# Expert gates: one-hot rows by VectorE with two per-partition operands, three of eight plain rows by ScalarE

## The chip, the cores and the metric

One Trainium2 chip, one core. The metric is the device time of one execution in microseconds.

## What is computed

Two transformer-like blocks over 256 tokens of width 2048. The change touches one step of the first, the retrieval of single-neuron experts:

```python
v1, i1 = lax.top_k(s1, PEER_TOPK)            # 8 heads, 16 of 128 keys, for two halves
v2, i2 = lax.top_k(s2, PEER_TOPK)
...
top_s, pos = lax.top_k(cand, PEER_TOPK)
idx = jnp.take_along_axis(cand_idx, pos, axis=-1)      # expert = i1 * 128 + i2
gate = jax.nn.softmax(top_s, axis=-1)
...
w = gb * jax.nn.gelu(act, approximate=False)           # act: the expert's dot product with the token
return jnp.einsum('tk,tkd->td', w, v_sel)
```

Each token selects 8 x 16 = 128 experts out of 16384. The kernel doesn't gather them. It computes the activations of all 16384 experts, multiplies them by a gate that is zero for experts not selected, and multiplies the result by all of `expert_up`.

## The kernel before

Weights stream from HBM in tiles of 128x2048 (a ring of four slots, filled by SP's queue). For each tile ScalarE makes the high part (`hi_split`), VectorE, at times GpSimd, the low part (`lo_split`), and TensorE does three products per 128x128 block (`dense`). The phases follow one another in a fixed order: u, v, mix, gate, glu, attno, wout, wq, down0, up0, down1, up1, and then the second block. Each engine has its own instruction stream, and semaphores order them.

Between down0 and up0 lies the gate stage. By then three tables stand in SBUF, one column per token, with the token's 128 selected experts on the partitions: `kt[:, 0]` (first key index), `kt[:, 1]` (second key index) and `gp` (gate). For one token the dense gate is a 128x128 matrix over (second key, first key): the product of a one-hot matrix of the second keys with a one-hot matrix of the first keys in which each row carries its gate, summed over the 128 selections. That is one fp32 matmul per token, which the trace shows as two records.

The 256 tokens go in 32 groups of 8. Per group, with buffers in pairs (`n % 2`):

- VectorE, `onehots(n)` (from line 1582): two comparisons over 8 x 128 elements with `iota`, `oh1` from the first keys (semaphore `oh1_ready`) and, after a wait that the matmuls of group n-2 are done (`gate_mm`), `oh2` from the second keys (`oh2_ready`). Line 1592.
- ScalarE, `gates_weigh(n)` (line 744): eight activations of 128 elements, `gw` = `oh1` times the token's column of `gp`, a per-partition operand. Line 750.
- TensorE, `gates_pe(n)` (line 2224): waits for `oh2_ready` and `gw_ready`, then eight matmuls into two of eight PSUM banks. Line 2233.
- VectorE, `scale(n-2)` (line 1594): multiplies half of the gates of group n-2 into the activations `ab`. Line 1598.
- ScalarE, `gates_stage(n-2)` (line 757): after that `scale` copies the other half from PSUM to `stage` (line 763), and `gates_store(n-3)` sends a staged block to DRAM (line 771). It is read back in down1.

Groups 0 to 3 are written out, groups 4 to 31 run in a loop of 7 passes of 4 groups, where the token's column is addressed through a register. up0 (`up_pe`, line 2252) starts on TensorE when all 32 groups are scaled and staged. The three tables are copied from PSUM on VectorE before the stage (lines 1576, 1578). SP's queue and GpSimd have no part in the stage.

Of the kernel before, what the change touches and what calls it, by code (L numbers as in the profile page):

```python
# [16 lines left out]
F32 = mybir.dt.float32  # L17
F32R = mybir.dt.float32r
U32 = mybir.dt.uint32
ALU = mybir.AluOpType  # L20
ACT = mybir.ActivationFunctionType
AX = mybir.AxisListType.X

P = 128
# [13 lines left out]
TURN = 6.283185  # L38
MAGIC = 12582912.0
NEG = -1e30  # L40
REALIGN = 129
LOWEST = -3.4e38

# [150 lines left out]
def build(nc, stream, vecs, consts, x_in, ctx_in, ssm_b, ssm_c, subkeys, out):  # L194
    es = ExitStack()
    with es:
# [4 lines left out]
        def place(name, shape, dt, off):  # L201
            n = int(np.prod(shape[1:])) * 4
            assert base + off + n <= top, (name, off + n, top - base)
            mem[name] = nc.alloc_sbuf_tensor_at(name, shape, dt, offset=base + off)
            return mem[name]

        K = 1024
# [6 lines left out]
        o = (64 * K + NVEC * 4 + NCONST * 4 + 31) // 32 * 32  # L214
# [59 lines left out]
        kt = place("kt", [P, 2, T], F32, TA)  # L274
        gp = place("gp", [P, T], F32, TA + 2 * K)
# [10 lines left out]
        eq = place("eq", [P, 2, TOPK, TOPK], F32, TA + 9 * K)  # L286
        idle = 1 - N0["up0"] % 2
        oh2 = place("oh2", [P, 2, 8, P], F32, 32 * K + idle * 8 * K)
        oh1 = place("oh1", [P, 2, 8, P], F32, 48 * K + idle * 8 * K)
        gw = place("gw", [P, 2, 8, P], F32, TA + 4 * K)  # L290
        stage = place("stage", [P, 2, 8, 8, 8], F32, TA + 12 * K)
        stage_end = place("stage_end", [P, 8, 8, 8], F32, TA + 8 * K)
# [72 lines left out]
        def C(name, a=0, b=None):  # L365
            s, n = CONST[name]
            return cst[:, s + a:s + (n if b is None else b)]
# [8 lines left out]
        def S(name):  # L376
            if name not in sems:
                sems[name] = es.enter_context(nc.semaphore(name))
            return sems[name]
# [91 lines left out]
        def tokens(n, i, s, a=0, m=8):  # L471

            return slice(8 * n + a, 8 * n + a + m) if i is None else bass.ds(i * 8 * s + 8 * n + a, m)
# [30 lines left out]
        def _(act):  # L504
# [134 lines left out]
            for j in range(12):  # L639
                t = Tile("gate", j)  # L640
# [24 lines left out]
            for h in range(HEADS):  # L665
                t = Tile("glu", h)
# [44 lines left out]
            for j in range(16):  # L711
                t = Tile("wq", j)
# [16 lines left out]
            with act.Fori(0, SELECT, 1) as i:  # L729
                for j in range(4):  # L730
                    t = Tile("down0", j, i, 4)
# [5 lines left out]
            with act.Fori(0, 16 - SELECT, 1) as i:  # L737
                for j in range(4):
                    t = Tile("down0", j, i, 4, skip=4 * SELECT)
# [1 line left out]
                    down_act(t, i * 4 + (j + 4 * SELECT))  # L741
            act.sem_inc(S("sel_acts"), 1)

            def gates_weigh(n, i=None, s=0):

                g = of_group(n, i, s)
                act.wait_ge(S("oh1_ready"), g(1))
                act.wait_ge(S("gate_mm"), g(1))
                for t in range(8):
                    m = act.activation(gw[:, n % 2, t], oh1[:, n % 2, t], ACT.Copy, scale=gp[:, tokens(n, i, s, t, 1)])  # L750
                m.then_inc(S("gw_ready"), 1)

            def staged(n):

# [19 lines left out]

            act.wait_ge(S("keys_ready"), 2)
            for n in range(4):
                gates_weigh(n)
            gates_stage(0)
            gates_stage(1)
            gates_store(0)  # L780
            with act.Fori(0, 7, 1) as i:
                for n in range(4, 8):
                    gates_weigh(n, i, 4)
                    gates_stage(n - 2, i, 4)
                    gates_store(n - 3, i, 4)
            for n in range(30, 32):
# [11 lines left out]
            for k in range(8):  # L798
                for j in range(8):
                    t = Tile("down1", 8 * k + j)  # L800
# [13 lines left out]
            for p in range(8):  # L814
                for k in (2 * p, 2 * p + 1):
                    m = act.activation(xc[:, k], xc[:, k], ACT.Identity, bias=md(0, 0, k, 1), scale=md(0, 1, k, 1))
# [46 lines left out]
            for j in range(8):  # L863
                t = Tile("agate", j)
# [20 lines left out]
            for x, (kind, hh) in enumerate(LATENT):  # L885
                t = Tile("mla", x)
# [188 lines left out]
            for h in range(HEADS):  # L1075
                for b in range(2):
                    act.wait_ge(S("h1max_ready"), 2 * h + b + 1)
                    act.activation(xt(2 * b, 2), bank(4 + b).rearrange("p (a t) -> p a t", a=2), ACT.Exp,
                                   bias=st[:, b:b + 1], accum_out=st[:, 4 + b:5 + b]).then_inc(S("h1exp_done"), 1)
# [97 lines left out]
        def _(dve):  # L1177
# [103 lines left out]
            for j in range(8):  # L1281
                t = Tile("u", j)
# [28 lines left out]
            for tt in range(2):  # L1311
                t = Tile("v", tt)
# [114 lines left out]
            for h in range(HEADS):  # L1427
                t = Tile("glu", h)
# [12 lines left out]
                for b in range(2):  # L1441
                    m = dve.tensor_scalar(sco[:, b], sco[:, b], st[:, 10 + b:11 + b], None, ALU.mult)
                m.then_inc(S("prb_ready"), 1)
                lo_split(dve, t.next(), 0)
                if h % 2:
# [6 lines left out]
                    g = gates[:, 16 + h - 1:16 + h + 1]  # L1452
# [14 lines left out]
            for j in range(KC):  # L1467
                t = Tile("attno", j)
# [12 lines left out]
            for j in range(KC):  # L1481
                t = Tile("wout", j)
# [99 lines left out]
            def onehots(n, i=None, s=0):  # L1582

                g = of_group(n, i, s)
                if i is not None or n >= 2:
                    dve.wait_ge(S("gw_ready"), g(-1))
                for o, f, ready in ((oh1, 0, S("oh1_ready")), (oh2, 1, S("oh2_ready"))):
                    if f:
                        dve.wait_ge(S("gate_mm"), g(1))
                    key = kt[:, f, tokens(n, i, s)].unsqueeze(2).to_broadcast([P, 8, P])  # L1590
                    io = C("iota").unsqueeze(1).to_broadcast([P, 8, P])
                    dve.tensor_tensor(o[:, n % 2], key, io, ALU.is_equal).then_inc(ready, 1)

            def scale(n, i=None, s=0):

# [59 lines left out]
            for k in range(16):  # L1655
                for j in range(4):
                    t = Tile("down1", 4 * k + j)
# [346 lines left out]
        def _(pe):  # L2004
# [219 lines left out]
            def gates_pe(n, i=None, s=0):  # L2224

                g = of_group(n, i, s)
                if i is not None or n >= 4:
                    pe.wait_ge(S("gates_in"), g(-3))
                    pe.wait_ge(S("g_staged"), g(-3))
                for ready in ("oh2_ready", "gw_ready"):  # L2230
                    pe.wait_ge(S(ready), g(1))
                for t in range(8):
                    m = pe.matmul(gate_banks(n)[:, t], oh2[:, n % 2, t], gw[:, n % 2, t], start=True, stop=True)  # L2233
                m.then_inc(S("gate_mm"), 1)
# [412 lines left out]
```

## Time and profile before

| | |
|---|---|
| median of 3 timed runs | 3958.54 us (3949.42, 3958.74, 3958.54) |
| profiled execution | 3950.52 us, span 3948.7 us |
| mean granted TensorE clock | 0.987 |
| TensorE matmul busy | 96% |
| VectorE, ScalarE, GpSimd busy | 58%, 45%, 19% |
| chain that ended last | TensorE 87%, VectorE 5%, ScalarE 3% |

The profile is of one execution; times in it are in microseconds from the start of the span. An instruction's duration reaches from its start to the end of its writes, and the next one on the same engine may start before that end. Idle time before an instruction is put down to what released it. A row of the timeline merges equal instructions that follow one another: the time is that of all of them together. The granted clock is the share of 2.4 GHz that TensorE got; 0.5 is 1.2 GHz. DVE is VectorE, ACT ScalarE, PE TensorE, PEld its weight loads, POOL GpSimd; a name with q is the engine's sequencer.

### The profile page before, as it was taken

Reading aid. Unit: us, or ns where it says so; the run is one execution under the profiler, and the core shown is the slowest. Engines: PE = TensorE matmul, PEld = TensorE weight load, DVE = VectorE, ACT = ScalarE, POOL = GpSimd, SP = SyncE. Lnnn points to the kernel's source line nnn. Section 1 sums busy time; section 2 is a strip of 40 time slices with the busy share of each in tenths; the row PEclk is TensorE's granted clock in tenths of the full one; section 3 lists DMA queues with packets and bytes.
Section 4 is the critical chain, followed back from the end, with each engine's and each line's share of the span. In section 5 each row is a group of like instructions: output and inputs, shape, how many; then the busy total and the mean of one; then the engine's idle time right before and its main releaser. Section 6 shows DMA issues by size and latency. Waiting matters only on the chain.

```text
span 3948.7 us, 74703 instructions
## 1 busy us (share of the span) xinstructions
PE 3779.4 (96%) x30988; PEld 3553.6 (90%) x30988; DVE 2271.5 (58%) x3296; ACT 1758.4 (45%) x2536; POOL 767.9 (19%) x443
## 2 busy tenths in 40 slices
PE   7999999999999979999999999999999999899997
PEld 6776679899999969999999999999799999889887
DVE  5877767534777595555555555532433334657556
ACT  4446666544455584333444344422222223243674
POOL 4888751144200000000000000000000002113223
PEclk9999999999999999999999999999999999999999
DMA  5898853454555535555556555523522223224333
GB/s 213 333 361 342 332 206 139 161 187 167 182 195 195 189 98 183 194 195 208 216 216 213 202 191 192 191 86 107 168 96 98 96 88 137 86 75 150 118 104 132
DMA packets 142749, 695.19 MB, mean 176 GB/s; under 512 B 44384, under 2 KB 54752, under 8 KB 62816
## 3 DMA queue, kind: packets, MB, share of 16 engines
q1 hardware_dynamic: 89952, 641.77, 45.1%
q10 hardware_dynamic: 52608, 50.74, 3.9%
q8 instruction: 138, 2.26, 0.2%
q14 instruction: 51, 0.42, 0.0%
HBM read 672.54 MB, written 19.92 MB: 175 GB/s over the span
## 4 chain that ended last, share of the span: by engine, by line
PE 87%; DVE 5%; ACT 3%; DMA 2%; issue 1%; POOL 1%; ACTq 1%; DVEq 0%; SPq 0%; POOLq 0%
PE banks L433 56%; PE banks L2252 17%; PE banks L2060 2%; PE banks L2322 1%; PE banks L2083 1%; PE banks L2158 1%; PE banks L2425 1%; PE banks L2032 1%; PE banks L2491 1%; PE banks L2466 1%; ACT gw L750 1%; ACT w_hi L397 1%; PE banks L2341 1%; DVE w_lo L405 1%; POOL w_lo L405 0%
## 5 line engine op out<-in xcount | busy, mean ns | idle before, releaser
L433 PE MATMUL banks<-h_hi,w_hi 128*128 128x256 f32 x6432 | 1639.4, 282 | 53.2 <-DVE h_lo L1243 13.9
L433 PE MATMUL banks<-h_hi,w_lo 128*128 128x256 f32 x6432 | 1614.9, 278 | 0.0
L433 PE MATMUL banks<-h_lo,w_hi 128*128 128x256 f32 x6432 | 1614.6, 278 | 0.0
L397 ACT CAST w_hi<-ring 128x1024 fp32r<-128x1024 f32 x986 | 984.8, 1048 | 1017.7 <-PE banks L433 430.8
L405 DVE TENSOR_TENSOR w_lo<-ring,w_hi 128x1024 fp32r<-128x1024 f32 x784 | 946.3, 1240 | 517.6 <-ACT w_hi L397 513.5
L433 PEld LDWEIGHTS banks<-h_hi,w_hi 128*128 128x128 f32 x6432 | 1140.1, 189 | 102.2 <-issue 78.3
L433 PEld LDWEIGHTS banks<-h_hi,w_lo 128*128 128x128 f32 x6432 | 1137.7, 189 | 1.2 <-issue 0.2
L433 PEld LDWEIGHTS banks<-h_lo,w_hi 128*128 128x128 f32 x6432 | 1138.0, 189 | 0.0
L405 POOL TENSOR_TENSOR w_lo<-ring,w_hi 128x1024 fp32r<-128x1024 f32 x202 | 506.5, 2517 | 1624.5 <-ACT w_hi L397 1624.5
L2252 PE MATMUL banks<-wp_hi,w_hi 128*128 128x256 f32 x2048 | 567.1, 277 | 5.4 <-DVE wp_lo L1625 5.1
L2252 PE MATMUL banks<-wp_hi,w_lo 128*128 128x256 f32 x2048 | 566.6, 277 | 0.0
L2252 PE MATMUL banks<-wp_lo,w_hi 128*128 128x256 f32 x2048 | 566.5, 277 | 0.0
L2252 PEld LDWEIGHTS banks<-wp_hi,w_hi 128*128 128x128 f32 x2048 | 385.2, 188 | 6.0 <-DVE ab L1664 3.6
L2252 PEld LDWEIGHTS banks<-wp_lo,w_hi 128*128 128x128 f32 x2048 | 385.4, 188 | 0.0
L2252 PEld LDWEIGHTS banks<-wp_hi,w_lo 128*128 128x128 f32 x2048 | 385.2, 188 | 0.0
L1160 POOL TENSOR_TENSOR h_lo<-xc,h_hi 128x512 fp32r<-128x512 f32 x8 | 10.3, 1288 | 1450.9 <-ACT h_hi L819 1450.9
L722 ACT ACTIVATE ab<-banks 128x256 f32 (+1 forms) x128 | 49.1, 384 | 337.1 <-PE banks L433 336.9
L1623 DVE TENSOR_SCALAR wp_hi<-ab 128x256 fp32r (+1 forms) x128 | 37.6, 294 | 262.0 <-PE banks L2252 261.9
L2233 PE MATMUL banks<-gw,oh 128*128 128x128 f32 x512 | 66.1, 284 | 30.8 <-ACT gw L750 30.8
L2233 PEld LDWEIGHTS banks<-gw,oh 128*128 128x128 f32 x512 | 61.1, 196 | 35.8 <-issue 34.1
L1328 DVE TENSOR_TENSOR td<-banks,rot 128x512 f32<-128x512 f32 x64 | 43.6, 681 | 77.4 <-PE banks L2032 62.7
L1846 DVE SCALAR_TENSOR_TENSOR XX<-banks,mods,XX 128x256 f32<-128x256 f32 x48 | 21.7, 480 | 111.7 <-PE banks L433 105.8
(388 smaller groups left out, 4239.5 us busy)
## 6 DMA issues: line engine op xcount, KB each, us to landing
ring<-in_stream_dram SPq DMA_DIRECT2D x555, 1024.0 KB, 4.8
spare<-in_stream_dram SPq DMA_DIRECT2D x30, 1024.0 KB, 7.7
cst<-in_stream_dram SPq DMA_DIRECT2D x23, 1024.0 KB, 7.7
g_in<-g_out ACTq DMA_DIRECT2D x8, 1024.0 KB, 6.5
g_out<-stage ACTq DMA_DIRECT2D x31, 256.0 KB, 2.6
heads_d<-stg ACTq DMA_DIRECT2D x4, 1024.0 KB, 8.4
hb<-heads_d ACTq DMA_DIRECT2D x8, 512.0 KB, 3.9
X<-in_x_in_dram SPq DMA_DIRECT2D x2, 1024.0 KB, 6.8
```

The costliest lines, as they stand in the source:

```text
L397: act.copy(w_hi[:, t.par, s], weights(t.slot)[:, s]).then_inc(hi_done, 1)
L405: eng.tensor_tensor(w_lo[:, t.par, s], weights(t.slot)[:, s], w_hi[:, t.par, s].bitcast(F32), ALU.subtract).then_inc(lo_done[h], 1)
L433: m = pe.matmul(bank(b, e - a, a), w[:, t.par, k], x(k)[:, a:e], start=first and a == 0, stop=last and e == n, skip_group_check=e - a < n)
L722: act.activation(ab[:, row], bank(t.bank(), T), ACT.Gelu).then_inc(acc_free[t.bank()], 1)
L750: m = act.activation(gw[:, n % 2, t], oh1[:, n % 2, t], ACT.Copy, scale=gp[:, tokens(n, i, s, t, 1)])
L1328: dve.tensor_tensor(td[:], src, r[:, 0:1].to_broadcast([P, 2, T]), ALU.mult)
L2032: m = pe.matmul(bank(4 + (u + w) % 2, T, f * T), b_st[s_, c0 % 2, d, f], qku[s_, 20 + c0], start=True, stop=True)
L2060: m = pe.matmul(banks[32 * j:32 * j + 32, 7, :], csp[:, 4 * (q % 4) + j, a:a + 32], weights(t.slot)[:, 4 * j:4 * j + 4], start=(q % 64 == ...
L2083: m = pe.matmul(banks[32 * j:32 * j + 32, 6, 0:T], c_out[:, c0 % 2, v + w, sel], pq[(u + w) % 3][:, f, z], start=(v < 4 and n == 0), stop= ...
L2158: m = pe.matmul(bank(t.bank(), T, half * T), w[:, t.par, 2 * k + half], x[:, k], start=(k + n == 0), stop=(k == 7 and n == 2))
L2233: m = pe.matmul(gate_banks(n)[:, t], oh2[:, n % 2, t], gw[:, n % 2, t], start=True, stop=True)
L2252: m = pe.matmul(bank(k // 2, T, k % 2 * T), w[:, t.par, k], x[:, j % 2], start=(first and j == 0 and n == 0 and k % 2 == 0), stop=False, s ...
```

## The change

`oh1` goes. VectorE makes `gw` itself, in one instruction per token with two per-partition operands: compare `iota` with the token's first key, multiply by its gate. It makes five of the eight rows of `oh2` with one tensor_scalar each. ScalarE no longer weighs; it makes the other three rows of `oh2` in two steps, the distance |key - iota| into `away`, and Relu(1 - distance), which is 1 where they are equal and 0 elsewhere. Each engine signals once per group (`hot_dve`, `hot_act`), and both wait for the matmuls of group n-2 before they begin a group.

```diff
@@ place
-        oh1 = place("oh1", [P, 2, 8, P], F32, 48 * K + idle * 8 * K)
+        away = place("away", [P, ACT_HOTS, P], F32, 48 * K + idle * 8 * K)      (ACT_HOTS = 3)
@@ ScalarE
-            def gates_weigh(n, i=None, s=0):
+            def gates_hot(n, i=None, s=0):
                 g = of_group(n, i, s)
-                act.wait_ge(S("oh1_ready"), g(1))
                 act.wait_ge(S("gate_mm"), g(1))
-                for t in range(8):
-                    m = act.activation(gw[:, n % 2, t], oh1[:, n % 2, t], ACT.Copy, scale=gp[:, tokens(n, i, s, t, 1)])
-                m.then_inc(S("gw_ready"), 1)
+                if i is not None or n:
+                    act.wait_ge(S("hot_act"), g(0))
+                for a in range(ACT_HOTS):
+                    m = act.activation(away[:, a], C("iota"), ACT.Abs, bias=kt[:, 1, tokens(n, i, s, 8 - ACT_HOTS + a, 1)],
+                                       scale=-1.0)
+                m.then_inc(S("away_ready"), 1)
+                act.wait_ge(S("away_ready"), g(1))
+                for a in range(ACT_HOTS):
+                    m = act.activation(oh2[:, n % 2, 8 - ACT_HOTS + a], away[:, a], ACT.Relu, bias=C("ones", 0, 1), scale=-1.0)
+                m.then_inc(S("hot_act"), 1)
@@ VectorE
             def onehots(n, i=None, s=0):
                 g = of_group(n, i, s)
-                if i is not None or n >= 2:
-                    dve.wait_ge(S("gw_ready"), g(-1))
-                for o, f, ready in ((oh1, 0, S("oh1_ready")), (oh2, 1, S("oh2_ready"))):
-                    if f:
-                        dve.wait_ge(S("gate_mm"), g(1))
-                    key = kt[:, f, tokens(n, i, s)].unsqueeze(2).to_broadcast([P, 8, P])
-                    io = C("iota").unsqueeze(1).to_broadcast([P, 8, P])
-                    dve.tensor_tensor(o[:, n % 2], key, io, ALU.is_equal).then_inc(ready, 1)
+                dve.wait_ge(S("gate_mm"), g(1))
+                for t in range(8):
+                    tok = tokens(n, i, s, t, 1)
+                    if t < 8 - ACT_HOTS:
+                        dve.tensor_scalar(oh2[:, n % 2, t], C("iota"), kt[:, 1, tok], None, ALU.is_equal)
+                    m = dve.tensor_scalar(gw[:, n % 2, t], C("iota"), kt[:, 0, tok], gp[:, tok], ALU.is_equal, ALU.mult)
+                m.then_inc(S("hot_dve"), 1)
@@ TensorE
-                for ready in ("oh2_ready", "gw_ready"):
+                for ready in ("hot_dve", "hot_act"):
                     pe.wait_ge(S(ready), g(1))
```

## Rows read from the trace of the kernel before

**Rows 1.** The page, its line on the engines' busy time.
```profile
PE 3779.4 (96%) x30988; PEld 3553.6 (90%) x30988; DVE 2271.5 (58%) x3296; ACT 1758.4 (45%) x2536; POOL 767.9 (19%) x443
```

**Rows 2.** Stretch: us, busy PE, PEld, DVE, ACT, POOL, clock, DMA share, GB/s.
```profile
1440.00:1460.00 20.00, 14.44 (x117) 13.31 (x117) 20.00 (x22) 20.00 (x65) 0.00 (x0) 1.00 0.35 93
```

**Rows 3.** Groups by line and shape, 1388 to 1490 us.
```profile
L750 ACT ACTIVATE gw<-oh,gp 128x128 f32<-128x128 f32 x256 | 78.2, 395 | 3.9 <-PE banks L2233 1.3 <-DVE oh L1592 1.3 <-ACT stage L763 0.7
...
L1592 DVE TENSOR_TENSOR oh<-kt,cst 128x1024 f32<-128x1024 f32 x64 | 75.6, 1217 | 4.0 <-PE banks L2233 2.7 <-PE banks L433 1.3
...
L1598 DVE TENSOR_TENSOR ab<-ab,banks 128x512 f32 x28 | 19.0, 678 | 0.0
```

**Rows 4.** Timeline of the steady stage: start us, us, engine, line, instructions [idle before].
```profile
1472.71 2.35 DVE L1592 TENSOR_TENSOR oh<-kt,cst 128x1024 f32<-128x1024 f32 x2
...
1474.08 2.15 ACT L750 ACTIVATE gw<-oh,gp 128x128 f32<-128x128 f32 x7
...
1474.98 0.68 DVE L1598 TENSOR_TENSOR ab<-ab,banks 128x512 f32 x1
...
1475.57 2.35 DVE L1592 TENSOR_TENSOR oh<-kt,cst 128x1024 f32<-128x1024 f32 x2
...
1476.43 0.57 ACT L763 ACTIVATE stage<-banks 128x512 f32<-128x512 f32 x1
...
1476.92 1.28 ACT L750 ACTIVATE gw<-oh,gp 128x128 f32<-128x128 f32 x4
```

**Rows 5.** Timeline, the first comparisons and the first gate matmuls.
```profile
1390.42 5.76 DVE L1592 TENSOR_TENSOR oh<-kt,cst 128x1024 f32<-128x1024 f32 x5 [1.30 <-PE banks L433]
...
1394.32 5.44 PE L2233 MATMUL banks<-gw,oh 128*128 128x128 f32 x32 [3.93 <-ACT gw L750]
```

**Rows 6.** Timeline, the last gate matmuls and the last `scale`.
```profile
1485.25 2.02 PE L2233 MATMUL banks<-gw,oh 128*128 128x128 f32 x16 [0.84 <-ACT gw L750]
1487.31 0.69 DVE L1598 TENSOR_TENSOR ab<-ab,banks 128x512 f32<-128x512 f32 x1 [2.18 <-PE banks L2233]
```

**Rows 7.** ScalarE groups by line and shape, whole span.
```profile
L558 ACT ACTIVATE rot<-aph,vec 128x256 f32<-128x256 f32 x64 | 31.6, 494 | 0.0
...
L555 ACT ACTIVATE aph<-xph 128x256 f32<-128x256 f32 x64 | 26.4, 412 | 24.3 <-POOL xph L1126 24.3
...
L1016 ACT ACTIVATE hmr<-XX,mods 128x256 f32<-128x256 f32 x32 | 17.5, 593 | 5.7 <-DVE XX L1894 5.4
...
L819 ACT CAST h_hi<-xc 128x512 fp32r<-128x512 f32 x8 | 5.0, 622 | 0.3
```

**Rows 8.** Timeline of ScalarE in the mix phase.
```profile
235.97 0.42 ACT L595 ACTIVATE qku<-us 128x256 f32<-128x256 f32 x1
...
238.45 0.41 ACT L555 ACTIVATE aph<-xph 128x256 f32<-128x256 f32 x1
...
238.88 1.28 ACT L556 ACT_TABLE_LOAD   x1
```

**Rows 9.** VectorE tensor_scalar groups by line and shape, whole span.
```profile
L1623 DVE TENSOR_SCALAR wp_hi<-ab 128x256 fp32r x120 | 35.3, 294 | 250.0 <-PE banks L2252 250.0
...
L1990 DVE TENSOR_SCALAR XX<-XX,small 128x512 f32<-128x512 f32 x32 | 14.1, 484 | 0.6
...
L1442 DVE TENSOR_SCALAR sco<-sco,small 128x256 f32<-128x256 f32 x32 | 9.9, 351 | 0.6
...
L1203 DVE TENSOR_SCALAR s5w<-s5w 128x64 f32<-128x64 f32 x1 | 0.2, 194 | 0.0
```

**Rows 10.** Timeline of VectorE, the pair of line 1442.
```profile
649.39 0.62 DVE L1442 TENSOR_SCALAR sco<-sco,small 128x256 f32<-128x256 f32 x2
```

**Rows 11.** Sources L1592 and L750: sequencer rows, ns min/median/max, first and last start.
```profile
L1592 DVEq FUSED_REGOPS  x56: 57/57/93, 1400.3 to 1481.6; - x56
...
L750 ACTq FUSED_REGOPS  x224: 46/46/80, 1404.4 to 1483.3; - x112
```

**Rows 12.** A stretch early in the stage, columns as in rows 2.
```profile
1406.00:1408.00 2.00, 0.88 (x8) 0.91 (x9) 2.00 (x3) 1.57 (x5) 0.00 (x0) 1.00 0.03 7
```

More of the change, by code:

```diff
@@ L40 @@
 NEG = -1e30
+ACT_HOTS = 3
 REALIGN = 129
@@ L288, in build @@
         oh2 = place("oh2", [P, 2, 8, P], F32, 32 * K + idle * 8 * K)
-        oh1 = place("oh1", [P, 2, 8, P], F32, 48 * K + idle * 8 * K)
+        away = place("away", [P, ACT_HOTS, P], F32, 48 * K + idle * 8 * K)
         gw = place("gw", [P, 2, 8, P], F32, TA + 4 * K)
@@ L776, in _ @@
             for n in range(4):
-                gates_weigh(n)
+                gates_hot(n)
             gates_stage(0)
@@ L782, in _ @@
                 for n in range(4, 8):
-                    gates_weigh(n, i, 4)
+                    gates_hot(n, i, 4)
                     gates_stage(n - 2, i, 4)
```

## Prediction

> **What bounds the kernel now.** I read the page first: TensorE is busy for nearly the whole span, VectorE and ScalarE for about half of it [rows 1]. So a change to VectorE or ScalarE work counts only where TensorE waits for it. The view of stretches shows one such place, the gate stage between the end of phase down0 and the start of up0: in its steady part VectorE is busy 20.00 of 20 us, ScalarE 20.00 of 20, TensorE 14.44 [rows 2]. No other stretch is touched by the diff. The stage handles 32 groups of 8 tokens, and its groups by line and shape are 64 comparisons of 1217 ns (two per group), 256 scalings of 395 ns (eight per group) and the `scale` products of 678 ns [rows 3]. The timeline gives the cost in place, which is the start of an instruction to the start of the next one and is less than its duration. VectorE repeats after 1475.57 - 1472.71 = 2.86 us: two comparisons take 1474.98 - 1472.71 = 2.27, `scale` takes 0.59. So an instruction overlaps the next one by about 0.08 us (1.217 against 2.27 / 2). ScalarE has eight scalings at (2.15 - 0.39) / 6 = 0.294 and a `stage` read that takes 1476.92 - 1476.43 = 0.49, together 2.84 [rows 4]. Both engines set the pace at once, with TensorE's 2.02 us per group [rows 6] below them. From the first comparison at 1390.42 to the last `scale` at 1487.31 the stage costs 96.9 us, and the matmuls of up0 start right after it [rows 5, 6]. This is on the path: TensorE has no other work here.
>
> **ScalarE's part.** Eight scalings go (8 x 0.294 = 2.35 us per group). Three Abs and three Relu come, 128 elements each with one per-partition operand (the bias), as the scaling had one (the scale). By duration that is the same kind: with no such operand a 128x256 instruction takes 412 ns, with one 494, with two 593 [rows 7], so one operand costs 0.08 to 0.10 whichever it is. Six at 0.294 make 1.76. The Relus wait for the last Abs of their own group. The nearest row for such a self-wait is the cast behind its own engine's semaphore, with 0.3 us of idle time over 8, so 0.04 each [rows 7]. That, and the lost overlap of 0.09, make 0.13. With `stage` the group costs 1.76 + 0.13 + 0.49 = 2.38 against 2.84. The DMA issue of `gates_store` remains and lies beside the activations as before. Does Abs or Relu want another table? In the mix phase a Gelu at 235.97 is followed by an Abs at 238.45 with no load between; the load of 1.28 comes only for the Sin after it [rows 8]. down0 ends with Gelu, so Abs is free here. Relu stands in no row. Its bound is 0 to 2 loads in each of the 7 loop passes, 2.57 us, and the slack of ScalarE in four groups (below, 4 x 1.3 us) would cover most of that; I take 0.
>
> **VectorE's part.** Two comparisons over 1024 elements go, 2.27 us per group. Thirteen tensor_scalar instructions over 128 elements come: five plain ones with one per-partition operand, eight weighted ones with two. The nearest rows are tensor_scalar with one such operand: 128x256 in 351 ns, 128x512 in 484, against 294 for 128x256 with none [rows 9]. The slope is (484 - 351) / 256 = 0.52 ns per element, half the 1.04 of a tensor_tensor, so this kind runs two elements a cycle when source and destination lie in SBUF, as here. A pair of the 128x256 ones lasts 0.62 in all, so the second starts 0.62 - 0.351 = 0.27 after the first; no wait stands between them [rows 10]. With 128 elements less (0.067) one of ours takes 0.20. The same pair is the proof that the operand's cost does not vanish in the overlap: its fixed part is 0.27 - 0.133 = 0.14, twice that of the comparison (1.135 - 1.067 = 0.07). That a second arithmetic operation costs nothing is seen at 128x64, 194 ns with two operations in one instruction [rows 9], on the slope from 294.
> What a second per-partition operand costs on VectorE no row shows. Below: nothing, as both could be fetched together. Above: as much as the first, 351 - 294 = 0.057, rounded to 0.06. I take the upper end, by the nearest case, ScalarE, where the second adds 0.10 after the first added 0.08 [rows 7]. So the weighted one is 0.26.
> Per group: 5 x 0.20 + 8 x 0.26 = 3.08 us in place of 2.27; with `scale` the period is 3.67 in place of 2.86. With a free second operand it is 13 x 0.20 = 2.60, period 3.19. Neither is below ScalarE's 2.38 nor TensorE's 2.02: VectorE alone becomes the bound, and what ScalarE is relieved of is worth nothing. The break-even lies at an average of (96.9 - 18.3 - 2.25) / 32 / 13 = 0.184 per instruction (18.3 and 2.25: the sum, below).
>
> **Waits.** VectorE's wait for `gw_ready` goes. Its wait for `gate_mm` moves ahead of all 13 instructions; what is queued behind it is the whole group and the following `scale`. It asks that the matmuls two groups earlier be finished; they end some 2.1 us after VectorE leaves that group, with a `scale` and 3.08 us of the next group in between, so it is met. ScalarE gets the same wait, and one for its own Relus of the group before, which `stage` separates. TensorE waits for both engines; ScalarE, which starts its `stage` read when `scale` ends (0.09 after VectorE's next group began), has its Relus done 0.49 + 1.76 + 0.13 + 0.1 = 2.5 later, VectorE its 13 after 3.08, so VectorE comes last. GpSimd and SP have nothing here.
>
> **The sum.** VectorE starts at 1390.42 as before. 32 x 3.08 = 98.6, 31 x 0.59 = 18.3, then the overlap's 0.09, 0.1 to TensorE and 2.06 of matmuls (1487.31 - 1485.25 [rows 6]): the last `scale` starts at 1509.5, against 1487.31. That is +22.2 us. With the free second operand 32 x 2.60 = 83.2 gives 1494.2, +6.9. The profiled execution took 3950.5, so 3972.7 by its own time. The four executions shown (3949.4, 3950.5, 3958.5, 3958.7) have a mean of 3954.3, and the median of the timed three is 4.2 above that; I put the shift on the mean: 3976.5.
>
> **Rivals.**
> 1. *Both per-partition operands cost nothing* when small instructions follow one another. Then each takes 0.27 - 0.067 - 0.057 = 0.145; 13 make 1.88, the period is 2.47, about ScalarE's 2.38, and the stage ends at 1390.42 + 60.2 + 18.3 + 2.25 = 1471.1: -16.2 us, 3938. It decides the sign: below an average of 0.184 the kernel gets faster. Against it speaks the 0.62 of the pair [rows 10]; for it only that the pair is short. The Trainium skill's "VectorE: DVE Perf Modes" (The TRN2 errata) gives 58 + elements / speed-up cycles for an SBUF op, which would be an estimate of 0.127 us here, with no term for such an operand; by it the sum would be of this rival's sign, and the pair's row disagrees.
> 2. *The second operand is free*: +6.9, 3961, which a measurement can't tell from no change.
> 3. *Heavier still.* A comparison that runs at one element a cycle adds 0.067 x 13 x 32 = 28 us: +50. Or VectorE's sequencer becomes the limit: in the loop it spends 57 ns on the address of each comparison [rows 11], hidden below 1.2 us of work today; 21 such operands per group, each in series, are 1.2 us and +33 over 28 groups: +56. On ScalarE 46 ns hides below 0.294 [rows 11], which speaks against it, but VectorE's instructions are shorter. 4004 to 4010.
> 4. *TensorE's clock falls.* Today it idles 3.93 us before the first group and takes 5.44 us for the first two instead of 2 x 2.02 [rows 5, 6]: the first runs at 1.2 GHz. With 3.67 per group it would idle 1.6 each time. From 1406 to 1408 it was busy 0.88 of 2 us, less than it would be then, and the granted clock was 1.00 [rows 12], so 2.4 GHz should hold. At 1.2 GHz the groups would still fit in 3.67; only the last one and the start of up0 would cost, 2 to 4 us more.
> 5. *Nothing moves*, because some wait that I don't see paces the stage: VectorE's busy 20.00 of 20 leaves no room for one.
>
> **How the numbers follow.** Forecast as worked out 0.44; rival 2 0.22; rival 1 0.14; rival 3 0.14; the rest 0.06. A measurement of this kernel can tell about 0.3%, 12 us, from no change. Slower than that are the forecast, less a part of its spread that stays under 12 us, and rival 3: 0.57. Rival 2, that part and the rest: 0.28. Faster: rival 1 and a little of what lies between it and rival 2: 0.15. The range reaches from between rivals 1 and 2 (3943) to the heavy cases (4004) and leaves out most of rival 1 and half of rival 3.
>
> **What would show it.** In the changed profile: tensor_scalar rows on VectorE of about 285 ns (plain) and 345 ns (weighted), 416 of them in all, thirteen in about 3.2 us by the timeline; ScalarE idle 1.3 us per group, waiting for VectorE's `scale`; TensorE released by VectorE and not by ScalarE; the stage 119 us long; the same number of table loads. Plain and weighted with equal durations would mean rival 2; pairs less than 0.18 apart, rival 1. The prediction is wrong if the stage is shorter than 97 us.

## The result, and the profile after

The changed kernel takes 3978.7 us (median of 12 runs, 3970.7 to 3987.5), the kernel before 3958.6 in 12 runs on the same chip: ratio 1.0047, 95% interval 1.0033 to 1.0061. It is slower by 20 us; 3976.5 was forecast. The profiled execution took 3982.3 (span 3980.5) against 3950.5 (span 3948.7), 31.8 more.

The page of after, its line on busy time (answers to [rows 1]):

```profile
PE 3790.2 (95%) x30988; PEld 3563.7 (90%) x30988; DVE 2298.5 (58%) x3648; ACT 1749.1 (44%) x2472; POOL 767.6 (19%) x443
```

VectorE has 27 us more to do, ScalarE 9 us less; TensorE is busy 10.8 us longer with the same instructions. The stage by groups (answers to [rows 3]; the columns are count, busy us and mean ns, then the idle time before them with its releasers):

```profile
L1597 DVE TENSOR_SCALAR gw<-cst,kt,gp 128x128 f32<-128x128 f32 x256 | 77.8, 332 | 0.0
L2239 PE MATMUL banks<-gw,oh 128*128 128x128 f32 x512 | 69.2, 292 | 48.0 <-DVE gw L1597 35.3 <-ACT oh L757 12.7
...
L1596 DVE TENSOR_SCALAR oh<-cst,kt 128x128 f32<-128x128 f32 x160 | 43.6, 272 | 1.9 <-PE banks L434 1.3 <-PE banks L2239 0.6
L752 ACT ACTIVATE away<-cst,kt 128x128 f32<-128x128 f32 x96 | 31.5, 391 | 11.0 <-ACT stage L770 8.5 <-PE banks L2239 2.2
...
L1604 DVE TENSOR_TENSOR ab<-ab,banks 128x512 f32 x28 | 18.8, 671 | 0.0
L770 ACT ACTIVATE stage<-banks 128x512 f32<-128x512 f32 x31 | 18.5, 597 | 25.3 <-DVE ab L1604 23.1 <-DMA g_out<-stage 2.2
```

VectorE's three groups have 0.0 to 1.9 us of idle time before them in some 117 us. ScalarE waits 23.1 us for VectorE's `scale`, TensorE 48.0 us, most of it for VectorE. The steady stage by the timeline (answers to [rows 4]; start us, us, engine, line, instructions, idle before):

```profile
1454.79 0.28 DVE L1596 TENSOR_SCALAR oh<-cst,kt 128x128 f32<-128x128 f32 x1
1454.99 0.34 DVE L1597 TENSOR_SCALAR gw<-cst,kt,gp 128x128 f32<-128x128 f32 x1
1454.99 0.60 ACT L770 ACTIVATE stage<-banks 128x512 f32<-128x512 f32 x1 [0.57 <-DVE ab L1604]
1455.22 0.38 ACTq L778 DMA_DIRECT2D g_out<-stage  x1
1455.24 0.28 DVE L1596 TENSOR_SCALAR oh<-cst,kt 128x128 f32<-128x128 f32 x1
...
1455.87 0.98 ACT L752 ACTIVATE away<-cst,kt 128x128 f32<-128x128 f32 x3 [0.28 <-ACT stage L770]
...
1456.89 0.98 ACT L757 ACTIVATE oh<-away,cst 128x128 f32<-128x128 f32 x3
1457.83 0.67 DVE L1604 TENSOR_TENSOR ab<-ab,banks 128x512 f32 x1
...
1458.02 2.02 PE L2239 MATMUL banks<-gw,oh 128*128 128x128 f32 x16 [1.43 <-DVE gw L1597]
1458.43 0.27 DVE L1596 TENSOR_SCALAR oh<-cst,kt 128x128 f32<-128x128 f32 x1
```

A plain row is followed after 0.20 us (1454.79 to 1454.99), a weighted one after 0.25 (1454.99 to 1455.24). The 13 take 1457.83 - 1454.79 = 3.04, `scale` 0.60, the period is 3.64 (in the mean of the steady groups 3.03, 0.60 and 3.63; a plain row 0.196, a weighted one 0.256). The end of the stage (answers to [rows 6]):

```profile
1509.49 0.38 ACTq L778 DMA_DIRECT2D g_out<-stage  x1
1510.86 0.69 DVE L1604 TENSOR_TENSOR ab<-ab,banks 128x512 f32<-128x512 f32 x1 [0.95 <-PE banks L2239]
...
1512.14 0.60 ACT L770 ACTIVATE stage<-banks 128x512 f32<-128x512 f32 x1 [2.19 <-DMA g_out<-stage]
...
1512.64 0.59 ACT L770 ACTIVATE stage_end<-banks 128x512 f32<-128x512 f32 x1
...
1513.33 0.55 PE L2258 MATMUL banks<-wp_hi,w_hi 128*128 128x256 f32 x1 [2.50 <-ACT stage_end L770]
```

The same place in the kernel before:

```profile
1488.03 0.60 ACT L763 ACTIVATE stage_end<-banks 128x512 f32<-128x512 f32 x1 [0.26 <-DVE ab L1598]
...
1488.93 0.36 PE L2252 MATMUL banks<-wp_hi,w_hi 128*128 128x256 f32 x1 [1.66 <-DVE wp_lo L1625]
```

From the first comparison at 1393.62 to the last `scale` at 1510.86 the stage takes 117.2 us, 20.3 more than before. This agrees with the 20.1 between the medians. Of the 31.8 between the two profiled executions, 20.3 are the stage, 3.2 its later start (nothing ahead of it was changed), 2.4 lie between the last `scale` and up0 at full clock (0.85 of waiting and 1.5 of slow matmuls, below), and the rest lies in phases that the change doesn't touch. Executions of one kernel spread over some 20 us, so below the stage's length in each trace is the sharper measure. For every kernel it runs from VectorE's first instruction of `onehots` to the start of the last `scale`; e8 and e10 to e12 have two copies on VectorE ahead of that, 0.9 us in e8 and 0.6 in the others, which it leaves out.

TensorE's clock (stretch; busy time of PE, PEld, DVE, ACT, POOL; granted clock, DMA share, GB/s; answers to [rows 2, 12]):

```profile
1442.00:1444.00 2.00, 1.03 (x5) 0.77 (x5) 2.00 (x8) 1.32 (x5) 0.00 (x0) 0.50 0.34 92
...
1460.00:1480.00 20.00, 10.50 (x83) 9.56 (x83) 20.00 (x78) 14.14 (x40) 0.00 (x0) 1.00 0.28 75
1514.00:1516.00 2.00, 2.00 (x11) 2.00 (x11) 0.00 (x0) 0.00 (x0) 0.00 (x0) 0.50 0.87 219
```

Half busy, TensorE mostly keeps 2.4 GHz (1460 to 1480), but it got 1.2 in the first groups, as in the kernel before, from 1442 to 1448, and at the start of up0 until 1516.6.

### The profile page after: what moved, and what is told of

Read it like the earlier page. It is cut to its first block, busy times and chain, and to the rows that moved or that the text cites. A ratio compares the mean times of both kernels' runs of the same rounds, so it can differ in the third digit from the quotient of the medians.

```text
span 3980.5 us, 75139 instructions
## 1 busy us (share of the span) xinstructions
PE 3790.2 (95%) x30988; PEld 3563.7 (90%) x30988; DVE 2298.5 (58%) x3648; ACT 1749.1 (44%) x2472; POOL 767.6 (19%) x443
## 4 chain that ended last, share of the span: by engine, by line
PE 86%; DVE 7%; ACT 2%; DMA 2%; issue 1%; POOL 1%; DVEq 0%; ACTq 0%; SPq 0%; POOLq 0%
PE banks L434 55%; PE banks L2258 17%; PE banks L2066 2%; PE banks L2328 1%; PE banks L2164 1%; PE banks L2089 1%; PE banks L2431 1%; DVE gw L1597 1%; PE banks L2038 1%; PE banks L2497 1%; PE banks L2472 1%; ACT w_hi L398 1%; DVE oh L1596 1%; DVE rq L1395 1%; PE banks L2347 1%
```

## The experiments

In this table the stage is as measured, the other columns are of VectorE: what the one-hots of a group cost by the timeline, and what it waited in all for gate matmuls. Work and waits together give the stage: 32 groups, 31 `scale` of 0.60 (18.6 us), and the waits. For after: 32 x 3.03 + 18.6 + 1.5 = 117.1. All come out within 1 us, but for e2, e8 and e10, where VectorE waits over 20 times and loses the overlap of neighbours each time (some 2 us in all). The stage repeated within 0.2 us where its work was the same (after and e3); the total times of e1 to e6b and of e9 are of one execution each, and little rests on them.

| kernel | one-hots of a group, us | waits, us | stage, us |
|---|---|---|---|
| before | 2.27 | 5.0 | 96.9 |
| after | 3.03 | 1.5 | 117.2 |
| e1: gate a constant | 2.55 | 2.6 | 102.8 |
| e2: no per-partition operand | 1.77 | 15.8 | 93.1 |
| e3: column known in advance | 3.03 | 1.7 | 117.4 |
| e4: four rows by ScalarE | 2.83 | 3.1 | 112.6 |
| e9: e4, store issued earlier | 2.83 | 2.2 | 111.7 |
| e6b: no row by ScalarE | 3.62 | 1.5 | 135.9 |
| e5: plain rows in one instruction | 2.79 | 1.2 | 108.9 |
| e8: two-byte oh1, key innermost | 2.00 | 28.0 | 113.1 |
| e10: two-byte oh1 in pairs | 1.93 | 12.0 | 94.2 |
| e11: e10, store issued earlier | 1.93 | 4.9 | 85.6 |
| e12: e11, six rows by ScalarE | 2.12 | 1.9 | 88.5 |

**What a per-partition operand costs VectorE: e1 and e2.** e1 takes the second one away, e2 both; the results of e1 and e2 lack the gates.

```diff
-  m = dve.tensor_scalar(gw[...], C("iota"), kt[:, 0, tok], gp[:, tok], ALU.is_equal, ALU.mult)
+  m = dve.tensor_scalar(gw[...], C("iota"), kt[:, 0, tok], 1.0, ALU.is_equal, ALU.mult)      # e1
+  m = dve.tensor_scalar(gw[...], C("iota"), 3.0, 1.0, ALU.is_equal, ALU.mult)                # e2
+  dve.tensor_scalar(oh2[...], C("iota"), 3.0, None, ALU.is_equal)                            # e2
```

> The weighted rows on VectorE keep both arithmetic operations, but multiply by the constant 1.0 in place of the token's gate, so that one per-partition operand is left of two; the gates are left out of the result. In the changed kernel the weighted instruction takes 0.254 us in place, the plain one 0.20, the stage from the first VectorE comparison to the last scale 117.2 us. Theory A, the second per-partition operand is what costs 0.054: each of the 13 takes 0.20, the group 3.2 in place of 3.63, the stage 103 us. Theory B, it is the second arithmetic operation that costs: nothing changes, 117.

> All 13 VectorE instructions of a group compare with the constant 3.0 and, where weighted, multiply by 1.0: no per-partition operand at all. The result is left wrong in all gates. Theory A, each such operand costs about 0.055: 0.14 to 0.15 per instruction, VectorE 2.5 per group; then ScalarE's chain (stage read, Abs, self-wait, Relu: 2.4 to 3.0 in the changed kernel's timeline) comes last, and the stage takes 81 to 92 us, less than the 96.9 of the kernel before. Theory B, a small VectorE instruction has a floor of 0.20 whatever its operands: 103. Theory C, neither operand matters: 117.

The groups of e1, and its timeline:

```profile
L1597 DVE TENSOR_SCALAR gw<-cst,kt 128x128 f32<-128x128 f32 x256 | 63.6, 280 | 0.0
...
L1596 DVE TENSOR_SCALAR oh<-cst,kt 128x128 f32<-128x128 f32 x160 | 44.8, 280 | 2.5 <-PE banks L434 1.3 <-PE banks L2239 1.2
```
```profile
1460.28 0.28 DVE L1597 TENSOR_SCALAR gw<-cst,kt 128x128 f32<-128x128 f32 x1
1460.47 0.28 DVE L1596 TENSOR_SCALAR oh<-cst,kt 128x128 f32<-128x128 f32 x1
1460.67 0.28 DVE L1597 TENSOR_SCALAR gw<-cst,kt 128x128 f32<-128x128 f32 x1
```

With the gate a constant the weighted row lasts exactly as long as the plain one (280 ns) though it still does two arithmetic operations, and the starts are 0.196 apart. The stage is 102.8 against 103 expected, the total 3967.0 with 3953.5 for before on the same chip. The groups of e2, and its timeline:

```profile
L2239 PE MATMUL banks<-gw,oh 128*128 128x128 f32 x512 | 65.9, 283 | 27.2 <-ACT oh L757 27.1
...
L1597 DVE TENSOR_SCALAR gw<-cst 128x128 f32<-128x128 f32 x256 | 47.9, 218 | 0.0
L1596 DVE TENSOR_SCALAR oh<-cst 128x128 f32<-128x128 f32 x160 | 35.2, 220 | 14.6 <-PE banks L2239 13.3 <-PE banks L434 1.3
```
```profile
1460.71 0.22 DVE L1596 TENSOR_SCALAR oh<-cst 128x128 f32<-128x128 f32 x1
1460.85 0.22 DVE L1597 TENSOR_SCALAR gw<-cst 128x128 f32<-128x128 f32 x1
1460.98 0.22 DVE L1596 TENSOR_SCALAR oh<-cst 128x128 f32<-128x128 f32 x1
```

Now the starts are 0.136 apart. So 0.136, 0.196 and 0.256 us for none, one and two (the expectations have 0.197 and 0.254 for the last two): each per-partition operand costs 0.06 on VectorE, and none is hidden by the overlap. These are costs at 128 elements. No run has the same comparison at another length, so that an operand costs a fixed time, and not a slower rate, is argued from the two equal steps and from the slope in [rows 9], which is of a multiplication. With 0.136 VectorE is no longer the bound: it waits 13.3 us for the matmuls ahead of its plain rows, and these wait for ScalarE's rows. In the loop the groups come 2.81 apart in the mean (a pass of four takes 2.83, 2.75, 3.2 and 2.5), the stage is 93.1, just above the 81 to 92 expected, and the total 3953.1. ScalarE's chain thus costs 2.8 a group, not the 2.38 of the prediction.

**Whether VectorE's sequencer sets the pace: e3.** The tokens' columns are addressed without the loop's register (`tokens(n, None, s, t, 1)`), so the gates of the later tokens are missing from the result.

> In the loop VectorE takes the token's columns at fixed addresses (those of the first pass) and not through a register, so that its sequencer has no address to work out; ScalarE is as before. The gates of the later tokens are left wrong. Theory A, the sequencer works beside the engine: the stage stays at 117 us within 0.5. Rival, the sequencer's 69 ns per instruction is part of the pace: 28 groups x 13 x up to 0.07, down to 92 us.

The stage takes 117.4. The address work, 69 ns in the sequencer (the source L1597 of after, ns min/median/max), is hidden behind 0.20 to 0.26 of work:

```profile
L1597 DVEq FUSED_REGOPS  x224: 69/69/75, 1405.8 to 1505.7; - x112
```

**How much ScalarE can take: e6b, e4, e9.** e6b undoes ScalarE's part (all 16 rows by VectorE), e4 gives it a fourth row (`ACT_HOTS = 4`), e9 is e4 with, in the loop, `gates_store(n - 3)` ahead of `gates_stage(n - 2)`.

> ScalarE's part of the change is undone: VectorE makes all eight plain rows besides the eight weighted ones, ScalarE only stages. VectorE's theory: 8 x 0.198 + 8 x 0.254 + 0.60 = 4.22 us per group, the stage 117.2 + 32 x 0.594 = 136 us; it would show that VectorE's own new work is the whole loss and that ScalarE's three rows take 19 us off it. Rival, ScalarE's two steps with their self-wait are part of the loss: less than 136. TensorE idles 2.2 us per group here; a stretch with granted clock 0.50 is likelier than before.

> ScalarE makes four of the eight plain rows in place of three, VectorE four in place of five. Theory A, VectorE alone sets the pace: one instruction of 0.20 less per group, 117.2 - 6.5 = 110.8 us for the stage, still more than the 96.9 of the kernel before. Rival, ScalarE's chain is nearly as long (TensorE waited for it in 7 of 31 groups): it grows by 0.59 per group to 3.0 to 3.6, TensorE waits mostly for ScalarE, and the stage takes 112 to 116 us.

> As the run with four rows on ScalarE (stage 112.6 us), with one thing moved: in the loop ScalarE issues the DMA of gates_store before it waits for VectorE's scale and stages, not after. Theory: ScalarE's sequencer, having waited for scale, has nothing queued ahead, so that the 0.38 us of the DMA issue stands between stage and the first Abs (0.80 from the start of stage to the start of Abs, where 0.49 to 0.57 would do); moved ahead it hides under the Relus, ScalarE's chain gets 0.2 to 0.3 shorter, and VectorE alone sets the pace: 110.8 us. Rival, the gap behind stage is not the DMA's but the waits': 112.6 again.

e6b: 135.9 and 3999.5 us, as expected: three plain rows are worth 32 x 3 x 0.20 = 19 us. e4: 112.6, in the range of the rival. The groups of e4:

```profile
L2239 PE MATMUL banks<-gw,oh 128*128 128x128 f32 x512 | 67.8, 288 | 44.8 <-ACT oh L757 41.2 <-DVE gw L1597 3.6
```

TensorE is now released by ScalarE nearly every time. But that isn't the bound: VectorE's `scale` starts at 1461.18 and 1464.61, 3.43 apart, and 2.83 + 0.60 = 3.43 is its own work. The 1.8 us more than 110.8 (after's 117.2 less 32 plain rows) lie at the two ends, where VectorE waits 3.1 us in place of 1.5, for the first matmuls and for the last. e9 moved what it should: ScalarE's first Abs comes 0.50 after the start of the `stage` read (1439.60 to 1440.10) in place of 0.81 in e4 (1455.10 to 1455.91). In the stage it brought 0.9 us of the 1.8 expected, and TensorE still waits 43.1 us for ScalarE. So a releaser in the list says who came last, not who sets the pace; the period does.

**The other way to make the plain rows: e5.** One tensor_tensor over 5 x 128 elements in place of five tensor_scalar.

```diff
+  h = 8 - ACT_HOTS
+  dve.tensor_tensor(oh2[:, n % 2, 0:h], kt[:, 1, tokens(n, i, s, 0, h)].unsqueeze(2).to_broadcast([P, h, P]),
+                    C("iota").unsqueeze(1).to_broadcast([P, h, P]), ALU.is_equal)
-      if t < 8 - ACT_HOTS:
-          dve.tensor_scalar(oh2[:, n % 2, t], C("iota"), kt[:, 1, tok], None, ALU.is_equal)
```

> The five plain rows on VectorE are made by one tensor_tensor comparison over 5 x 128 elements, as in the kernel before, instead of five tensor_scalar instructions; the rest is the changed kernel. By the rows of both kernels one comparison costs 0.07 + 640 / 0.96 ns = 0.74 us in place, the five 5 x 0.198 = 0.99 (five one-operand instructions measured 0.197 apart). My theory, that splitting is what costs (the fixed part is paid per instruction): 0.25 less per group, 8.0 us less than 117.2, so 109.2 for the stage. Rival, ScalarE's chain of 2.8 per group is next and takes part of it: 110 to 112.

It takes 809 ns, 0.735 in place, where the five take 1.0; the stage is 108.9 against 109.2 expected, the total 3975.0. At 128 elements the fixed cost and the operand eat more than the double rate brings: a plain row costs 0.147 in the broadcast comparison and 0.196 alone.

**A version built on what was found: e8, e10, e11, e12.** Start from the kernel before and make VectorE's first comparison cheap instead of ScalarE's scalings: keys and iota in two bytes (integers up to 127 are exact), `oh1` too, so that the comparison may run at two elements a cycle. VectorE makes one weighted row itself, ScalarE scales seven. e8 lays the key out innermost, so that ScalarE reads every eighth element.

```diff
+  key = key8[:, tokens(n, i, s)].unsqueeze(1).to_broadcast([P, P, 8])      # all bf16
+  dve.tensor_tensor(oh1[:, n % 2], key, iota8[:], ALU.is_equal)
-  for t in range(8):
-      m = act.activation(gw[:, n % 2, t], oh1[:, n % 2, t], ...)
+  for t in range(7):
+      m = act.activation(gw[:, n % 2, t], oh1[:, n % 2, :, t], ...)        # and row 7 by VectorE, as in after
```

> A version of the kernel before, not of the changed one. The one-hot rows of the first keys, which only ScalarE reads, are made in bf16 (keys and iota are integers up to 127, exact), from a copy of iota laid out 8 times with the tokens innermost, so that every operand of the comparison is 16 bits wide with step 1; VectorE makes one of the eight weighted rows directly (0.25), ScalarE the other seven. If such a comparison runs at two elements a cycle: VectorE 0.07 + 0.53 + 0.25 + 1.135 + 0.60 = 2.59 us per group, ScalarE 7 x 0.294 + 0.49 = 2.55, against 2.86 and 2.84: the stage 96.9 - 8.5 + 1.5 (two copies at its start) = 90 us, the kernel 7 us faster, 0.2%. Rivals: the comparison stays at one element a cycle (VectorE 3.12, the stage 107 us, 10 us slower); or ScalarE reads every eighth bf16 element at a lower rate and becomes the bound.

```profile
L753 ACT ACTIVATE gw<-oh,gp 128x128 f32<-128x128 bf16 x224 | 97.0, 542 | 3.2 <-PE banks L2242 1.3 <-DVE oh L1594 1.2 <-ACT stage L766 0.7
...
L1594 DVE TENSOR_TENSOR oh<-key,iota 128x1024 bf16<-128x1024 bf16 x32 | 21.9, 683 | 0.1
```

The comparison fell from 1217 to 683 ns, as hoped. But ScalarE's scaling rose from 395 to 542 ns, 0.416 from start to start, and ScalarE became the bound: 7 x 0.416 + 0.49 = 3.40 is the period. (The 0.435 of the next expectation is a fourth of the 1.75 that four scalings last, which counts the tail of the last one.) The stage is 113.1, the ratio 1.0035 (1.0023 to 1.0047). Was it the two bytes or the distance between elements? e10 holds `oh1` contiguous, and splits off an innermost pair for VectorE: `rearrange("p (k b) -> p k b", b=2)` for iota and output, and the key stored twice.

> As the half-width run, but the bf16 one-hot rows lie contiguous per token, as in the kernel before. To keep step 1 in every operand of the comparison each key stands twice side by side and the innermost dimension is a pair. The half-width run's comparison took 0.61 us in place for 1024 elements, so two a cycle, but ScalarE took 0.435 per scaling (1.75 / 4) where it reads every eighth element, against 0.294: 31 groups x 7 x 0.14 us, which made ScalarE the bound at 3.4 per group. Theory A, it is the stride that costs ScalarE: with contiguous rows 0.294 again, ScalarE 7 x 0.294 + 0.49 = 2.55, VectorE 0.54 (7 rows) + 0.26 + 1.14 + 0.60 = 2.54; the stage 96.9 - 0.3 x 32 + 0.75 = 88 us, the kernel 8 to 9 us (0.2%) faster than before. Theory B, reading bf16 costs it: 3.4 again, 113 us. Rival C, a pair as innermost dimension loses the two elements a cycle: VectorE 3.0, the stage about 102 us.

```profile
L753 ACT ACTIVATE gw<-oh,gp 128x128 f32<-128x128 bf16 x224 | 68.7, 389 | 8.7 <-issue 3.4 <-PE banks L2244 1.7 <-DVE oh L1595 1.3
...
L1595 DVE TENSOR_TENSOR oh<-key,iota_h 128x896 bf16<-128x896 bf16 x32 | 19.8, 617 | 0.0
```

It was the distance: 389 ns, 0.292 from start to start. VectorE keeps the fast comparison (617 ns for 896 elements). Yet the stage is 94.2 and not 88, and the time equal to before (0.9998, 0.9988 to 1.0008). The timeline of e10 shows what was missing:

```profile
1442.01 0.57 ACT L766 ACTIVATE stage<-banks 128x512 f32<-128x512 f32 x1
1442.14 0.38 ACTq L774 DMA_DIRECT2D g_out<-stage  x1
...
1443.13 2.15 ACT L753 ACTIVATE gw<-oh,gp 128x128 f32<-128x128 bf16 x7 [0.54 <-issue]
...
1444.95 0.38 ACTq L774 DMA_DIRECT2D g_out<-stage  x1
1445.18 0.57 ACT L766 ACTIVATE stage<-banks 128x512 f32<-128x512 f32 x1
...
1445.66 2.14 ACT L753 ACTIVATE gw<-oh,gp 128x128 f32<-128x128 bf16 x7
```

The three times in a loop pass that the store's issue comes after `stage` has begun, the scalings start 1.12 (1442.01 to 1443.13), 0.74 and 0.69 behind it; where it came before, 0.48 (1445.18 to 1445.66), as in [rows 4]. The mean of the four gaps is 0.76, and 7 x 0.294 + 0.76 = 2.82 is the mean period of e10, (1454.36 - 1443.13) / 4 = 2.81. So ScalarE bound it. e11 swaps the two calls in the loop, as e9 did; e12 moves one more row to VectorE.

```diff
-                    gates_stage(n - 2, i, 4)
                     gates_store(n - 3, i, 4)
+                    gates_stage(n - 2, i, 4)
```

> The kernel of e10 (two-byte oh1 with an innermost pair, seven rows scaled by ScalarE, one made by VectorE), and in the loop gates_store(n-3) is issued before gates_stage(n-2), not behind it. In e10 a group should have cost 2.52 us on VectorE (0.54 + 0.26 + 1.13 + 0.59) and 2.55 on ScalarE (7 x 0.294 + 0.49), and the stage 88, but it took 94.2: ScalarE stood 0.54 us with no releaser between its stage read and its next scalings in many groups, right behind the DMA issue of 0.38 in its sequencer. Theory A: that issue is what is missing. With it moved ahead, where it lies beside the wait for scale, those 0.54 go and the period falls to about 2.6: stage 88 to 90 us, total 4 to 6 us below e10, some 3950. Rival B: the engines wait for each other in turn (VectorE for gate_mm, ScalarE for oh1_ready and scale, TensorE for gw_ready) because both now cost nearly the same; then the idle time moves and the stage stays at 93 to 95 us.

> As e11, but ScalarE scales six rows and VectorE makes two by tensor_scalar with two per-partition operands. By durations VectorE costs 0.48 (128x768 at two elements a cycle) + 2 x 0.255 + 1.13 + 0.59 = 2.71 us per group, ScalarE 6 x 0.294 + 0.49 = 2.25. Theory A of e11 (a late issue): VectorE alone is the bound, the stage is 96.9 - 31 x 0.15 = 92 us, longer than e11's 88 to 90. Rival B (the engines wait for each other because they cost the same): the slack of 0.46 on ScalarE takes the idle time away, and the stage is 92 us, shorter than e11's 93 to 95. So the order of the two runs tells the theories apart.

The timeline of e11:

```profile
1441.49 0.59 ACT L766 ACTIVATE stage<-banks 128x512 f32<-128x512 f32 x1
...
1441.97 0.99 ACT L753 ACTIVATE gw<-oh,gp 128x128 f32<-128x128 bf16 x3
1442.70 0.38 ACTq L774 DMA_DIRECT2D g_out<-stage  x1
1442.85 1.28 ACT L753 ACTIVATE gw<-oh,gp 128x128 f32<-128x128 bf16 x4
...
1444.02 0.59 ACT L766 ACTIVATE stage<-banks 128x512 f32<-128x512 f32 x1
```

The gap is 0.48 and the period 1444.02 - 1441.49 = 2.53 us. The issue now falls beside the scalings and costs nothing: the three before it take 1442.85 - 1441.97 = 0.88, which is 3 x 0.294. The stage is 85.6 us. e11 takes 3946.3 us (median of 9) against 3957.2, ratio 0.9966 (0.9951 to 0.9981): faster than both kernels. e12: stage 88.5, 3948.5 us, ratio 0.9977 (0.9965 to 0.9988). e11's stage being the shorter is what theory A asked for; between the two total times the intervals don't decide. Both stages are about 3 us shorter than it said. For e12 that is because I subtracted from before's 96.9, which holds 5.0 us of waits where e12 has 1.9: 32 x 2.12 + 18.6 + 1.9 = 88.3. e11 waits as long as before, 4.9 us; there the period came to 2.52 and not to 2.6. In e11 the two engines cost the same, 1.93 + 0.60 on VectorE and 7 x 0.292 + 0.48 on ScalarE.

## Why the prediction was right, and where it was off

- **VectorE alone becomes the bound, and ScalarE's relief is worth nothing.** Right: the timeline's period is the 13 instructions and `scale`. The stage was put at 119.1 and took 117.2, the shift of its end at 22.2 and it is 20.3. Most of the difference is rounding: 3.03 us a group and not 3.08 is 1.6 us over 32 groups.
- **The plain row, 0.20.** Measured 0.196 (after, e1). The pair of [rows 10] gave this; the duration alone would have given 0.28, and durations in after are 272 and 332 ns, near the 285 and 345 named.
- **The second operand, between nothing and 0.06, taken at 0.06.** Measured 0.256 - 0.196 = 0.060 (after against e1). This was the term that decided, and the bound from the row nearest in kind, ScalarE's 494 to 593 [rows 7], was the better guide than a guess that both are fetched together. No row of the kernel before measured it on VectorE, so that it came out at the end of the bound was not known beforehand; rival 2 stood at 0.22 for that. Rivals 1 and 2 fall with it; e2 shows what rival 1 would have been worth: 93.1, and not the 81 of its sum, since ScalarE then binds.
- **The errata rule.** The Trainium skill's "VectorE: DVE Perf Modes" (The TRN2 errata) gives 58 + elements / speed-up cycles, an estimate of 0.127 us. e2 comes near it, 0.136, for the form with constants alone. For the forms with one or two per-partition operands it is short by 0.07 and 0.13, and the measurement decides.
- **Rival 3, one element a cycle or the sequencer.** Neither: e2's 0.136 leaves no room for 128 elements at one a cycle beside its fixed part, and e3's stage is unchanged.
- **ScalarE's chain, 2.38: mis-sized.** In e2, where it binds, a group costs 2.8. What failed was that the DMA issue of `gates_store` "lies beside the activations as before": the sum held nothing for it. In after it comes behind the start of the `stage` read, and the Abs starts 1455.87 - 1454.99 = 0.88 after that start, not 0.49; once in each loop pass it is 1.15 (0.56 idle where the others have 0.2 to 0.3). That the issue is what costs this is shown by e9 and e11, where moving it brings the gap back to 0.49 in nearly every group. Why it falls so late is only argued: in after ScalarE waits for `scale` with nothing queued, but in e10 it doesn't idle ahead of the `stage` read, and in three groups of four the issue comes late all the same. ScalarE idled 0.75 us a group ahead of `stage` (23.1 over 31), not 1.3, for the same reason. In after this shows as 7 waits of TensorE for ScalarE, 12.7 us in sum, which the prediction said wouldn't be. They cost little, as VectorE had 3.63 a group; e10 and e11 show the price where it counts, 8.6 us.
- **The table loads at 0.** Right: before and after have 164 loads each, and Abs stands behind the `stage` read with 0.19 to 0.56 us idle, which no load of 1.28 fits in.
- **TensorE's clock, "2.4 GHz should hold": wrong in part.** It was granted 1.2 GHz from 1442 to 1448 and at the start of up0. The second cost 1.5 us: the first 41 matmuls of up0 take 6.2 us from the first start to the last, against 4.6 before (0.21 apart at first, 0.11 later). That is less than the 2 to 4 us that rival 4 named as its price. Within the stage it cost nothing, as said: a group's matmuls at half speed (3.8 us in e6b at 1459.98) are about as long as VectorE's 3.63, and VectorE shows no wait there.
- **A late store, which the prediction didn't have.** The wait ahead of up0 grew from 1.62 behind the last `scale` to 2.47, and that is not the clock: the releaser is ScalarE's `stage_end`, which stands behind a `stage` read that waits until 1512.14 for a store issued at 1509.49. Before, the issue of that store was further ahead of the last `scale` (1484.51 against 1487.31), and VectorE released up0. In e5 the granted clock was 1.00 there and the wait 2.27 all the same, with the same releaser; in e9, e11 and e12, which issue the store earlier, it is 1.62 again. No run moves the call in the changed kernel itself.

```profile
1510.43 0.36 PE L2259 MATMUL banks<-wp_hi,w_hi 128*128 128x256 f32 x1 [2.31 <-ACT stage_end L770]
```

- **The sum.** 20.3 in place of 22.2 in the stage, 2.4 behind it that the sum didn't have, and the medians came out 20.1 apart, where one execution differs from the next by up to 20. That the time came so near the forecast, 3978.7 against 3976.5, is partly luck: the forecast took 3954.3 for the kernel before, whose median in 12 runs is 3958.6.

## What to carry to other kernels

Price a small VectorE instruction by start to start in a row of its own kind, and count its per-partition operands, each of which costs as much as some 115 elements (0.060 / 0.00052 us, the slope of [rows 9]); at 128 elements one broadcast tensor_tensor beats several tensor_scalar. When an engine is said to have slack, look where its sequencer issues DMAs: an issue that lay beside its work before can come to stand between two of its instructions when the timing changes, and can land too late for a buffer that is wanted at the end. Moving the call by one line was worth 8.6 us in e11, about as much as the whole cheaper comparison was expected to bring. Who released an engine is not who bounds it; compare the period with each engine's own work per period.

## What the runs showed of the hardware

- VectorE, fp32, 128 elements, SBUF to SBUF, from start to start: 0.136 us with constants (e2), 0.196 with one per-partition operand (e1), 0.256 with two (after); the second arithmetic operation is free (280 ns with and without, e1).
- A broadcast comparison in bf16 costs about half of one in fp32 per element: 128x896 with an innermost pair takes 617 ns (e10), 128x1024 with an innermost eight 683 (e8), against 1217 in fp32.
- ScalarE reads bf16 at a distance of 16 bytes more slowly: 542 ns (0.416 from start to start, e8) against 389 (0.292, e10) for 128 contiguous elements, though it writes the same fp32.
- A DMA issue on ScalarE's queue takes 0.38 us of its sequencer. Where it comes behind the start of a `stage` read, the next activation starts 0.2 to 0.4 later than the 0.49 of [rows 4], and once per loop pass 0.6 to 0.7 later (after: 0.79 to 0.88 and 1.15; e10: 0.69, 0.74 and 1.12; e11, with the issue moved, has 0.48 in every group of the loop).
- With TensorE busy about half of the time (10.50 of 20 us) the granted clock was 1.00 in most stretches and 0.50 in a few. In e6b, where TensorE sits idle longer between groups, it was 0.66 in these two stretches:

```profile
1420.00:1430.00 10.00, 6.70 (x32) 6.18 (x32) 10.00 (x42) 1.19 (x2) 0.00 (x0) 0.66 0.26 68
1440.00:1450.00 10.00, 7.54 (x41) 6.76 (x39) 10.00 (x42) 1.35 (x3) 0.00 (x0) 0.66 0.27 70
```

Which pattern of gaps brings the lower clock stays open; no run here was made to tell it. The length of the last gap alone doesn't: ahead of up0 TensorE sat idle 2.1 us in e1 and then got 0.50, 2.3 us in e5 and then got 1.00.
